# The opening of a two-layer decoder kernel: another order of steps, loads and buffers

**Profiler page.** How to read it: one execution, slowest core, us unless ns; L and a number is a source line. 1 busy time by engine, 2 the same in 40 slices (tenths; PEclk the granted TensorE clock), 3 DMA queues, 4 the chain that set the end, 5 groups by cost and what they waited for, 6 DMA issues and landing times.

```text
span 1723.3 us, 32714 instructions; the slowest of 8 cores (1709.1 to 1723.3 us)
## 1 busy us (share of the span) xinstructions
PE 1574.1 (91%) x11518; PEld 997.4 (58%) x11572; DVE 1117.6 (65%) x2227; ACT 988.1 (57%) x1794; POOL 702.6 (41%) x957
## 2 busy tenths in 40 slices
...
GB/s 165 204 235 76 74 75 50 35 65 103 135 100 85 80 124 101 101 48 138 75 177 96 43 38 39 37 27 73 93 142 108 79 165 130 113 68 171 132 63 134
DMA packets 58909, 172.23 MB, mean 100 GB/s; under 512 B 12992, under 2 KB 22592, under 8 KB 57728
## 3 DMA queue, kind: packets, MB, share of 16 engines
...
## 4 chain that ended last, share of the span: by engine, by line
PE 75%; DMA 8%; DVE 5%; ACT 5%; issue 4%; POOL 3%; another core or an unknown queue 0%; DVEq 0%; ACTq 0%; POOLq 0%; SPq 0%
PE ps_qkv L493 19%; PE ps_ring L493 18%; PE ps_pv L752 17%; PE ps_scores L493 13%; DMA sb_OV<-w_ada 4%; PE ps_ring L694 3%; DMA sb_OV<-w_in_u 3%; DMA sb_OV<-w_ffn_out 1%; ACT sb_OV L856 1%; DVE sb_OV L1163 1%; POOL sb_OV L1355 1%; ACT sb_OV L923 1%; PE ps_pv L493 1%; PE ps_scores L629 1%; POOL sb_OV L1337 1%
## 5 line engine op out<-in xcount | busy, mean ns | idle before, releaser
L1374 POOL TENSOR_TENSOR sb_OV<-sb_OV 128x368 bf16<-128x368 f32 (+2 forms) x264 | 260.3, 987 | 517.2 <-ACT sb_OV L886 428.7
L493 PE MATMUL ps_ring<-sb_OV 128*128 128x370 bf16 (+5 forms) x2294 | 370.3, 316 | 19.5 <-DMA sb_OV<-w_in_u 8.2
L493 PE MATMUL ps_qkv<-sb_OV 128*128 128x370 bf16 (+4 forms) x2012 | 361.5, 334 | 18.1 <-DVE sb_OV L1100 6.8
L752 PE MATMUL ps_pv<-sb_OV 128*128 128x368 bf16 (+2 forms) x2112 | 344.0, 325 | 10.3 <-DVE sb_XT L1209 7.3
L493 PEld LDWEIGHTS ps_ring<-sb_OV 128*128 128x128 bf16 x2312 | 222.4, 98 | 152.5 <-issue 25.7
L493 PEld LDWEIGHTS ps_qkv<-sb_OV 128*128 128x128 bf16 x2048 | 202.8, 100 | 158.2 <-issue 35.5
L752 PEld LDWEIGHTS ps_pv<-sb_OV 128*128 128x128 bf16 x2112 | 206.7, 98 | 144.9 <-issue 14.0
L493 PE MATMUL ps_scores<-sb_OV 128*128 128x370 bf16 (+2 forms) x1408 | 241.5, 324 | 0.0
L493 PEld LDWEIGHTS ps_scores<-sb_OV 128*128 128x128 bf16 x1408 | 137.3, 98 | 89.5
L881 ACT ACTIVATE sb_OV<-ps_qkv,sb_small 128x368 f32<-128x368 f32 (+2 forms) x180 | 119.6, 666 | 102.7 <-PE ps_qkv L493 102.7
L881 ACT ACTIVATE sb_OV<-ps_ring,sb_small 128x368 f32<-128x368 f32 (+2 forms) x172 | 114.1, 666 | 102.4 <-PE ps_ring L493 102.4
...
## 6 DMA issues: line engine op xcount, KB each, us to landing
...
sb_XT<-xT SPq DMA_DIRECT2D x7, 1024.0 KB, 21.4
...
sb_XT<-xT POOLq DMA_DIRECT2D x3, 1024.0 KB, 38.9
...
```

What stands on the lines that cost most here:

```text
L493: ins = e.matmul(out, a, b, start=i == 0, stop=i == len(pairs) - 1)
L752: ins = e.matmul(PS[4 + u % 2][:, 0:B.OW], WD[n % NWD][:, f, :], actT[:, f, o:o + B.OW], start=f == 0, stop=f == NF - 1)
L1374: e.tensor_tensor(actT[:, f, o:o + B.OW], conv[0][i][:, 0:B.OW], conv[1][i][:, 0:B.OW], ALU.mult)._wait_ge(*ACT_SILU.at((A.n, v))).then_in ...
```

**Starting point.**

- runs of the kernel before: 1724.87 us median (1722.27 to 1725.92)
- the profiled execution: 1724.87 us
- its span on the slowest core (core 2): 1723.3 us
- spans of the eight cores: 1709.1 to 1723.3 us
- PE busy: 1574.1 us, 91% of the span
- DVE, ACT, POOL busy: 1117.6, 988.1, 702.6 us

**Computes.**

```python
mod = jnp.dot(jax.nn.silu(c), p['w_ada']) + p['b_ada']
sh_a, sc_a, g_a, sh_f, sc_f, g_f = [m[:, None, :] for m in jnp.split(mod, 6, axis=-1)]
h = _rmsnorm(x, p['g_attn']) * (1 + sc_a) + sh_a
q, k, v, zu, zv = jnp.split(h @ p['w_in'], IN_SPLITS, axis=-1)
q = _rope(_rmsnorm(q...), pos);  k = _rope(_rmsnorm(k...), pos)
a_out = attend(q, k, v, p['sinks'])              # window of 128 keys
u = jax.nn.gelu(zu)
vg = _layernorm(jax.nn.gelu(zv)..., p['ln_g'], p['ln_b'])
s_out = _spatial_gate(u, vg, p['w_s'], p['b_s'])
x = x + g_a * (jnp.concatenate([a_out, s_out], axis=-1) @ p['w_out'])
...                                              # then a gated convolutional FFN
```

**Change tried.** In layer 0 alone, the list of steps is another. Both tiles are modulated first, then come the heads of B0, B1 and B2, the spatial weights, both scores of B1, zv and pv of B1, the heads of B3, and only then the rest of the gelus of T0 and T1 and the normalisation of T2. The chunks of w_ada start in B2 (before: in B0), and end in B15 (before: B13). The output of T0 goes in B3 (pairs 0 and 1) and B4 (pairs 2 and 3); before, it went one pair at a time in B2 and B3. A third buffer for chunks is laid over the columns of B0 in XT (for chunks 10, 13, 16 and so on), and POOL at step ada j loads chunk j + 3. The load order of POOL's queue is x tiles 0 and 1, chunks 0 to 7, the identity, w_in_q, tables, masks, w_in_z, w_in_u, x tiles 2 and 3, chunks 8, 9 and 10, w_out. SP issues x tile i (4 to 9) when ACT has squared tile i - 1. Layer 1's list of steps stays; it too has the third buffer.

```diff
+    if l == 0:
+        opening = [("sq", T0, 0), ("nrm", T0, 0), ("sq", T1, 0)] + modulate(T0)[1:] + modulate(T1)
+    if l == 0:
+        B0, B1, B2, B3 = blks[0:4]
+        start, g0, g1, T2 = 2, gelus(T0), gelus(T1), tiles[2]
+        steps = heads_of(B0) + heads_of(B1) + [("tqk", B0, 0)] + heads_of(B2) + [("tqk", B1, 0), ("wst", l, 0), ("bias", l, 0), ("bias", l, 1)]
+        steps += [("sc", B1, 0), ("mask", B1, 0), ("sc", B1, 1), ("mask", B1, 1)]
+        steps += g0[0:1] + [("pv", B1, 0), ("on", B1, 0), ("lnst", B1, 0), ("lnr", T0, 0), ("xh", B1, 0)]
+        steps += heads_of(B3) + [("tqk", B2, 0)]
+        steps += g1[0:1] + g0[1:] + [("lnst", B2, 0)] + g1[1:] + [("lnst", B3, 0)]
+        steps += [("to", B1, 0), ("z", B1, 0), ("mix", B1, 0), ("lnr", T1, 0), ("xh", B2, 0)] + norm(T2)
...
+        late = [2, 3] if l == 0 and i == 4 else []
...
+        steps += [("wo", T0, p) for p in late] + [("xadd", T0, p) for p in late]
...
-        if l == 0 or i > 1:
+        if i > 1:
             steps += ada(2 if l == 0 else 1, B)
...
-        WAp = [ca.view(at_ada + 4096 * i, [8, 256], BF16) for i in range(2)]
+        WAp = [ca.view(at_ada + 4096 * i, [8, 256], BF16) for i in range(2)] + [XT[:, :, 0:128].bitcast(BF16)]
...
                     if kind == "ada":
-                        if X + 2 < (NLATE if l == 0 else 48):
+                        if X + NSLOT < (NLATE if l == 0 else 48):
                             e.wait_ge(*PE_MOD.at(X))
-                            load_ada(X + 2)
+                            load_ada(X + NSLOT)
...
-                    e.wait_ge(*WINZ_IN.at(0))
-                    tables(0)
                     e.wait_ge(*PE_MOD.at(NPRE - 1))
                     spatial(0)
-                    e.wait_ge(*X_IN[2].at(0))
-                    for i in range(3, 10):
+                    for i in range(4, 10):
+                        e.wait_ge(*ACT_SQ.at(tiles[i - 1].n))
                         load_x(i)
```

More of the change, by code:

```diff
@@ L115, in norm, with heads_of @@
         return [("sq", T, 0)] + modulate(T)
-    opening = norm(tiles[0]) + (norm(tiles[1]) if l == 1 else [])
-    steps = gelus(tiles[0]) + (norm(tiles[1]) if l == 0 else [])
-    heads01 = [[("qkv", B, 0), ("ss", B, 0), ("qn", B, 0), ("rope", B, 0)] for B in blks[0:2]]
-    if l == 1:
-        steps = steps[:1] + heads01[0] + steps[1:] + heads01[1]
-    else:
-        steps += heads01[0] + heads01[1]
-    steps += stats(tiles[0]) + [("xh", B, 0) for B in tiles[0].full] + [("tqk", blks[0], 0)]
-    unmixed, unscaled = None, []
+    def heads_of(B):
+        return [("qkv", B, 0), ("ss", B, 0), ("qn", B, 0), ("rope", B, 0)]
+    T0, T1 = tiles[0:2]
+    unmixed, unscaled, start = None, [], 0
+    opening = norm(T0) + norm(T1)
+    if l == 0:
[9 more added lines that the diff above has]
+        steps += [("to", B1, 0), ("z", B1, 0), ("mix", B1, 0), ("lnr", T1, 0), ("xh", B2, 0)] + norm(T2)
+    else:
+        steps = gelus(T0)
+        steps = steps[:1] + heads_of(blks[0]) + steps[1:] + heads_of(blks[1])
+        steps += stats(T0) + [("xh", B, 0) for B in T0.full] + [("tqk", blks[0], 0)]
     for i, B in enumerate(blks):
+        if i < start:
+            continue
         T, attn = B.T, not B.kv_only
@@ L131, in layer_flow @@
         pairs = [] if before is None else ([0, 1, 2, 3] if len(T.blks) == 1 else [2 * B.b, 2 * B.b + 1])
+        if before is T0 and l == 0:
+            pairs = [0, 1] if last else []
         h1, h2 = pairs[:len(pairs) // 2], pairs[len(pairs) // 2:]
+        if before is T0 and l == 0:
+            h1, h2 = [], pairs
+        late = [2, 3] if l == 0 and i == 4 else []
         tail = len(blks) - 1 - i
         xs = [[(k, after2, j) for k in ("xr", "h")] if after2 else [] for j in range(4)]
-        if i == 15:
+        if i == (16 if l == 0 else 15):
             steps += [("kv", None, 0)]
@@ L156, in layer_flow @@
             steps += [("sq", after2, 0)]
-        if i == 1:
+        if l == 1 and i == 1:
             steps += [("bias", l, 0), ("bias", l, 1)]
@@ L794, in squares_x @@
                     e.wait_ge(*PE_QKV.at(plans[T.l][0][T.idx - 2].blks[-1].n))
+                    if T.l == 0 and T.idx < 4:
+                        e.wait_ge(*PE_U.at((T.n - 2, 1)))
                 elif T.l == 1:
@@ L1247, in _ @@
                 scaled_x(plans[0][0][0], j)
+            for j in range(4):
+                scaled_x(plans[0][0][1], j)
             for l in range(2):
@@ L1263, in load_ada @@
             def load_ada(j):
-                e.dma_start(out=WAp[j % 2][:, :, :], in_=I["w_ada"][j * 128:(j + 1) * 128, :].rearrange("p (k c) -> p k c", k=8)).then_inc(*WAP_IN[j % 2].up(j, 16))
+                e.dma_start(out=WAp[(j + 1) % NSLOT][:, :, :], in_=I["w_ada"][j * 128:(j + 1) * 128, :].rearrange("p (k c) -> p k c", k=8)).then_inc(*WAP_IN[(j + 1) % NSLOT].up(j, 16))
             def load_up(l, p, f):
```

34 lines of the change are left out of this document (20 added, 14 removed).

**Forecast.** PE's list bounds the kernel: an opening of some 140 us waits for bytes, the steady part for chunks. Gains 11 + 7.8 - 0.3 = 18.5 us off span 1723.3, plus 1.6 outside: 1706.4 us, range 1698 to 1715.

**Effect.** Change in run time: -0.50%.

| | before | after | forecast |
|---|---|---|---|
| median | 1723.57 us (1722.13 to 1725.92) | 1715.12 us (1713.22 to 1717.37) | 1706.4 (1698 to 1715) |
| ratio | | 0.9950, 95% interval 0.9932 to 0.9969 | 0.989 |
| spans of the cores in the profiled execution | 1709.1 to 1723.3 | 1700.0 to 1715.5 | |
| mean of those spans | 1717.9 | 1708.2 | |
| its slowest cores | 2 and 7 | 1 and 7 | |

The kernel is faster by 8.5 us. 18.5 were forecast, from 1724.87 us. In a second measurement (experiment 9) the same pair stood at 1714.36 and 1727.90 us, ratio 0.9923 (0.9907 to 0.9939). The median of the changed kernel is nearly the same in both; that of the kernel before is 4 us apart. Those 4 us are in its slowest core and not in its mean one: the mean of its eight spans is 1717.9 us in the first (one execution) and 1718.6 in the second.

A forecast was written before the change was run, and what follows sets the result against it.

The forecast's parts named there:

- Steady part: B4 to B14: the third buffer removes waits for chunks of w_ada; gain 11 us, bounds 8 to 12.
- T0's pairs 2 and 3 in B4: In B4: doing these output pairs of T0 there in addition costs 1.9 us.
- B14 and B15: These blocks now carry four chunks that were done before; charged 0.3 us, at most 2.
- Opening up to B4: Start to B4's scores: B4 at 136.1, as good as 138.0, against 145.8; gain 7.8 us, bounds 3 to 14.
- steps 3 and 4: Opening: heads in series until B2's qn at 73.2, then spatial weights and two score groups, 5 us, to 78.2.
- step 5: Opening: zv and pv of B1, B3's projection, zv and u of T0 and T1; 20.1 us, to 98.3.
- step 6: Opening: all of T2's normalisation, then an exponential; 12.4 us, to 110.7, with a PE stall 9 us long.
- step 7: Opening, B2: score, two chunks, then a projection at the lower clock up to B3's scores; B3 starts at 126.8.
- Step 8: Opening, B3: a short block without its large output pair takes 9.3 us, so B4 starts at 136.1.
- B (chunk waits stay): Rival, steady part: chunks still land late despite the third buffer, only the opening counts; 1717 us; chance 0.06.
- D (x tiles late): Rival, paced x tiles: they come too late and slow the kernel; at 33 us landing, 1737 us; chance 0.03.
- A: Rival, opening: its serial matmuls stay at the lower clock, opening gains 0, total 10.7 us; 1714 us; chance 0.12.

The follow-up runs named there:

- experiment 9: The changed kernel itself, unaltered, measured again against the kernel before on another chip: 1714.36 us, ratio 0.9923.
- Experiment 3: The changed kernel with T0's output pair 0 moved between the two scores of B3, its addition behind B3's chunks: ratio 0.9906 to the kernel before.
- experiment 6: The changed kernel with x tiles 4 to 9 issued in one go once x tile 3 has landed: 1716.63 us, ratio 0.9938 to the kernel before.
- experiment 7: The kernel before with the third chunk buffer and paced x, old order of steps and loads: 1708.54 us, ratio 0.9893.
- experiment 8: The kernel before with paced x alone, two chunk buffers, old order of steps and loads: 1721.01 us, ratio 0.9953.
- experiment 1: The kernel before with the third chunk buffer and nothing else: 1717.59 us, ratio 0.9945.
- both moves: The changed kernel with T0's output pair 0 between B3's scores and T2's normalisation split around B2's exponentials: ratio 0.9895 to the kernel before.

**Why the forecast was off by half.**

The median lies 0.1 us above the upper end of the range, and 8.7 above the forecast. By the prediction's own steps:

**Steady part (11, bounds 8 to 12).** On core 2 it was 11.6: B6 to B14 went from 122.8 to 111.2, four pairs at 27.8, no wait for a chunk. The mechanism and its size were right for that core. But core 2 was one of the three with the most of these waits: 8.7 us from 140 to 320 us, beside 9.1 on core 7 and 8.8 on core 5, where core 0 had 4.0. The mean core gained 7.7 between B6 and B14 (120.0 to 112.3), and some 1.2 more between B4 and B6, where the mean core took 29.0 before and core 2 27.8: 8.9 in all. Not all of the 1.2 are waits for chunks; on core 0 before, a group of output pairs at the lower clock is the cause. Core 1 gained 1.5 from B6 to B14 (117.15 to 115.64); its chunk waits fell only from 5.4 us to 2.4. After, from 140 to 320 us, PE's waits on it say:

```profile
PE ps_pv L515 <- DMA sb_XT<-w_ada: 1.4, 1, 1.4
...
PE ps_pv L515 <- DMA sb_OV<-w_ada: 1.0, 2, 0.7
```
The slowest core of another run is another core, and the time is its time. This is the first step that failed: the sum was made on the slowest core of one execution as if it stayed the slowest. It is worth 3.1 of the 7.8 us that are missing at B16 (13.8 gained on core 2, 10.7 in the mean, 18.5 forecast). The other 4.7 are missing on core 2 as well, and they are terms of the sum that were mis-sized, as follows.

**T0's pairs 2 and 3 in B4 (1.9).** 4.9 us on core 2 (32.7 for 27.8), the largest of these terms: it was too small by 3.0. The matmuls were counted, the ring banks that they need were not: 1.8 us of wait for DVE, then matmuls at the lower clock. Experiment 3 took away 2.2 of it. The prediction named no engine that could be late there.

**B14 and B15 (0.3, at most 2).** 1.4 on core 2 and in the mean. Inside the bounds; I took the cheap end of a range without a row that spoke for it.

**Opening up to B4 (136.1; 9.7 ahead, before the charge for T0's pairs).** The end came out, the steps on the way only in part. On core 1, with the forecast in brackets: chunk 7 at 40.38 (40.4), first qkv at 51.49 (53.1), zv of B1 at 76.78 (78.2), the gelus through at 95.0 (98.3), the second score of B2 at 109.32 (110.7), B3 at 125.05 (126.8), B4 at 136.85 (136.1). So w_in_q was 1.6 us early; steps 3 and 4 took 25.3 us as said (25.1); step 5 was 1.8 too long (the projection of B3 ran in 2.76, at the upper clock, and 4.0 were taken); step 6 was 1.9 too short (14.3 for 12.4); step 7 fitted (15.7 for 16.1). Step 8 was 2.5 too short: B3 took 11.8 us, on core 1 and in the mean, and not 9.3. It put the bare exponential down as 1.0 and the projection behind it at the upper clock; the wait was 2.03, and the projection took 4.32 us. With an output pair between the scores (experiment 3) B3 takes 10.3. That the errors of steps 2 and 5 and those of 6 and 8 cancel to 0.8 us is luck. In the mean B4 came at 136.2, 8.0 us ahead and not 9.7, because the mean core had it at 144.3 before and not at 145.8.

**The sum** for the mean core at B16 is 8.0 + 8.9 - 4.8 - 1.4 = 10.7, as measured (321.4 - 310.7), against 9.7 + 11 - 1.9 - 0.3 = 18.5. The misses are 1.7, 2.1, 2.9 and 1.1. For core 2 it is 8.5 + 11.6 - 4.9 - 1.4 = 13.8 (324.5 - 310.8). The rest of its 16.1 came behind B16.

**Behind B16.** The prediction held that what is gained is kept. The 10.7 us of the mean core are 9.7 in the mean span of the profiled executions and 8.5 in the median time. Behind B16 the cores take 1393.2 to 1398.8 us before and 1393.2 to 1403.2 after, and the slowest core lies 5.4 us above the mean before and 7.3 after. Whether the change has a part in that stays open.

**The paced x.** The prediction put the 20 us of DMA time that it frees down as "with which the bytes come earlier", so as a cause of the opening's gain. This step failed too: in this order it is no cause (experiment 6). In the old order it would have been worth 7 (experiments 7 and 8). The old opening was bound by bytes, as the table by stage said; the new one, from the first projection on, by three engines that hand over in series.

**Rivals.** B (chunk waits stay) is out: from 140 to 320 us PE waits for chunks 2.4, 2.2 and 1.6 us on cores 1, 4 and 7 and not at all on the five others, where it waited 4.0 to 9.1 us before, and experiment 1 has the gain by the buffer alone. Two of these are a little above the 2 us that the prediction gave as a sign. D (x tiles late) is out by the page of after, its DMA issues (KB each, median us to landing):

```profile
sb_XT<-xT SPq DMA_DIRECT2D x6, 1024.0 KB, 7.8
```

A is out in its form: zv and u at 83.76 and 88.93 ran at the upper level (8 matmuls in 1.89 us, 56 short ones in 6.27). Its total, 1714, nearly came out nonetheless, for other reasons. What no rival held is that the parts of the change work against each other: without the new order of steps and loads, the two small parts would have given 15.7 us at B16, with it they give 10.7. What inside of the order costs these 5 us is shown for three places (B3 to B4, 11.8 us where experiment 7 has 10.2; B4 to B6, 4.7 longer than there; B14 to B16, 1.4 longer); the opening up to B3 pays 3.0 back. The order of the loads and that of the steps were not tried apart.

A version better than both kernels came out twice: the old order with third buffer and paced x (1708.54 us, 0.9893), and the new order with both moves (1709.52 us, 0.9895). They can't be told apart.
